# Own-token products of the second layer split by column sides into two PSUM banks; expert gathers wait for their own slot

## The chip, the cores and the metric

One Trainium2 chip; the program runs on all 8 cores (two dies of four). Each core has a matrix engine (TensorE, PE; its weight loads are listed as PEld), VectorE (DVE), ScalarE (ACT), GpSimd (POOL) and a queue that issues loads (SyncE, SP). The metric is device time in microseconds of the slowest core, as the median of several executions. Lower is better.

## The reference, cut to what matters

The reference is a two-layer transformer stack on 256 tokens of width 1024. The first layer (mixer, cross attention, gated feed-forward) is computed by every core for all tokens and lies ahead of everything below. In the second layer each core owns 32 tokens. The part that matters is its end, in float32:

```python
g = sigmoid(merge_logit)                         # (tokens, 2, 1024)
up = einsum('bsnc,ncd->bsnd', ys, w_branch)      # ys: the two attention outputs
h = h + (sum(g * up, axis=2)) @ w_out
u = rmsnorm_2(h, norm_ffn)
q = u @ peer_wq                                  # 8 heads x 2 lists x 128
s1, i1 = top_k(q1 @ subkeys[:, 0], 16)           # per head and list
s2, i2 = top_k(q2 @ subkeys[:, 1], 16)
idx, w = top 16 of the 256 sums s1 + s2          # 128 experts a token
h = h + sum_k w_k * gelu(u . peer_u[idx_k]) * peer_v[idx_k]
out = rmsnorm_2(h, norm_final)
```

## The kernel before, in words

**Layout of the own tokens.** A row of 1024 columns of the 32 own tokens is kept as four column quarters of 256, stacked over the 128 partitions (quarter n on partitions 32n to 32n+31). `own_chunk` (L892) multiplies one 128-row chunk of the contraction: four matmuls, one for each quarter, each with the same 128x32 stationary operand and 256 moving columns of the weight piece, into one accumulator in `acc`. Float32 shows in the trace as two records a matmul, so a chunk is eight records. Its last matmul raises `own_used`.

**Weights.** SP loads 60 pieces of 512 KB for these products, in the order of use, into places of SBUF that earlier pieces have left; `landings()` (L140) works out each piece's place and the count that frees it. The last eight pieces loaded wait for `own_used` 26 to 33. PE waits for a piece where it uses it (`own_piece`, L883).

**Products in order on PE** (L1356 to L1430): `branch(0)` of four chunks; `attended_T(1)`, the transpose of the second attention output; `branch(1)`; the merged rows transposed into one bank (`mT`); `wout` of eight chunks; the transposed sum (`xT2`); the query product, `query(0)` of eight chunks with the sum of squares (`ssum`) between; one chunk of `query(1)`; `lists(0)`, which turns the queries (`pqT`) and multiplies by the keys (`ps`); `expert_rows`; the other seven chunks of `query(1)`; `lists(1)`. Each step's whole result passes through DVE or ACT before PE's next step: L2561 (gate times product), L2562 (copy), L2565 (sum), L2461 (gain), L1874 and L1876 (ACT copies).

**Banks.** `jobs()` (L231) lists the uses of the four ring banks in order; a use waits until the use four places ahead of it has been read.

**Routing on DVE** (L2578 to L2640), for half h of the heads: `sixteen` finds the 16 best of each list with two rounds of MAX8, FIND_INDEX8 and MATCH_REPLACE8; the sums, 16 best again, and the expert numbers follow (L2632, which raises `routes`). The DVE sequence is half 0, the split of the rows (`expert_rows`, L2576), half 1, then the softmax weights.

**Gathers.** POOL waits until the last weight piece has been used (`through(pool, ("pq", 7), 1)`) and then for `routes`. It gathers token t's 128 rows of `experts` (8 KB each, 1 MB together) by an indirect DMA into slot t % 7 (L1940); from the eighth on it waits for `expert_used`, which PE raises when token t-7 is done. Six slots lie where the weight stream's places 0 to 11 were, slot 6 in places 12 and 13. For each token DVE takes the product with the token's row (L2653), ACT the gelu (L1891, L1892), and PE adds the 128 value rows (L1455).

Of the kernel before, what the change touches and what calls it, by code (L numbers as in the profile page):

```python
# [6 lines left out]
P = 128  # L7
# [223 lines left out]
def jobs():  # L231
# [110 lines left out]
    job(("ysT", 1), "ysT_ready")  # L342
    job(("mT",), "mT_ready")
    job(("xT2",), "u_ready")
    job(("ssum",), "rms_u")
    for h in range(2):
        job(("pqT", h), "pq_turned")
        job(("ps", h), "ps_copied")
        if h == 0:
            job(("xeR", 0), "xe_split")  # L350
            job(("xeR", 1), "xe_split")
    while len(out) % NB:
# [8 lines left out]
def build(nc, a):  # L361

    with ExitStack() as ctx:
# [21 lines left out]
        at += NFIX  # L385
        experts = [sb(f"experts{r}", at + r * 2 * DM, 2 * DM) for r in range(NUV - 1)]
        whole = sb("whole", at, 3 * NR * PC).rearrange("p (r n) -> p r n", r=3 * NR)
# [160 lines left out]

        experts.append(area[:, further_at:further_at + 2 * DM])
        assert pl.at <= AREA - -(-NOWN // 8) * 8  # L550
# [121 lines left out]
        def _(pe):  # L672
# [686 lines left out]

            branch(0)  # L1360
            attended_T(1, on)
            branch(1)


            b = bank(("mT",))
            for br in range(2):
                pe.wait_ge(S("merged"), br + 1)
                for h in range(2):
                    ins = mm(b[:, h * P:(h + 1) * P], mg[:, br, h * P:(h + 1) * P], ident, start=br == 0 and h == 0,
                             stop=br == 1 and h == 1)  # L1370
            done(ins, ("mT",))
            pe.wait_ge(S("mT_ready"), 1)
            pe.wait_ge(S("merge_sigmoid"), 2)
            for c in range(KC):
                own_chunk(acc[:, 0, 0, :], ("wout", 0), gT, c, KC - 1)


            pe.wait_ge(S("xo_added"), 1)
            quarters_T(("xT2",), xo)

# [4 lines left out]

            def query(h, first, last):

                for c in range(first, last):
                    own_chunk(acc[:, h, 1 - h, :], ("pq", 4 * h), uT, c, KC - 1)

            def expert_rows():


                pe.wait_ge(S("xe_ready"), 1)
# [7 lines left out]
            def lists(h):  # L1402

                pe.wait_ge(S("pq_rows"), h + 1)
                quarters_T(("pqT", h), pqr[:, h, :])
                pe.wait_ge(S("pq_turned"), h + 1)
                b = bank(("ps", h))
                for i in range(2):
                    j = 2 * h + i
                    for g in range(HG):  # L1410
                        ins = mm(b[g * TO:(g + 1) * TO, i * NKEY:(i + 1) * NKEY], qlist[:, j, g * TO:(g + 1) * TO],
                                 keys[:, 4 * g + j, :], start=True, stop=True)
                done(ins, ("ps", h))

            pe.wait_ge(S("u_ready"), 1)
            pe.wait_ge(S("merged"), 2)
            query(0, 0, 2)
            done(squares_sum(bank(("ssum",)), 1), ("ssum",))
            query(0, 2, KC)
            pe.wait_ge(S("ld_own_then_keys"), 32)  # L1420
            query(1, 0, 1)
            lists(0)
            expert_rows()
            query(1, 1, KC)
            lists(1)


            def spread_row(t):

                if t < 2:  # L1430
                    pe.wait_ge(S("pq_rows"), 2)
# [10 lines left out]
            spread_row(1)  # L1442
            for q in range(NB):
                _, sem, value = JOBS[len(JOBS) - NB + q]
                if sem != "pad_free":
                    pe.wait_ge(S(sem), value)
# [15 lines left out]
        def _(act):  # L1462
# [394 lines left out]
            root_ready()  # L1857
            act.wait_ge(S("xo_added"), 1)

# [11 lines left out]
            act.wait_ge(S("xe_ready"), 1)  # L1871
            for h in range(2):
                through(act, ("pq", 4 * h + 3), 1)
                link(A(pqr[:, h, :], acc[:, h, 1 - h, 0:QC], ACT.Copy, scale=rstd_u), "pq_rows")  # L1874
                b = got(act, ("pqT", h))[:, 0:2 * P].rearrange("p (k m) -> p k m", k=2)
                link(A(qlist[:, 2 * h:2 * h + 2, :], b, ACT.Copy), "pq_turned")  # L1876
                if h == 0:
                    for n in range(2):
                        b = got(act, ("xeR", n))[0:TO]
                        link(A(xrows[0:TO, n * 512:(n + 1) * 512], b, ACT.Copy), "xe_high")  # L1880
            for h in range(2):
# [12 lines left out]
            root_ready()  # L1894
            act.wait_ge(S("xo_added"), 2)
            squares(2)
# [5 lines left out]
        def _(pool):  # L1902
# [50 lines left out]
        def _(dve):  # L1953
# [603 lines left out]

            for br in range(2):
                dve.wait_ge(S("merge_sigmoid"), br + 1)
                through(dve, ("branch", 2 * br + 1), 1)  # L2560
                link(tt(mg[:, br, :], mg[:, br, :], acc[:, 1, br, 0:QC], ALU.mult), "merged")  # L2561
            link(V.tensor_copy(gT.rearrange("p q h t -> p h q t"),  # L2562
                               got(dve, ("mT",))[:, 0:QC].rearrange("p (h q t) -> p h q t", h=2, q=NQ)), "mT_ready")
            through(dve, ("wout", 3), 1)
            link(tt(xo, xo, acc[:, 0, 0, 0:QC], ALU.add), "xo_added")  # L2565
            link(with_gain(uT, ("xT2",), "g_ffn2"), "u_ready")
            dve.wait_ge(S("rms_u"), 1)
            link(V.reciprocal(rstd_u, rms_u))
            link(stt(out=xe, in0=xo, scalar=rstd_u, in1=O("gain_u"), op0=ALU.mult, op1=ALU.mult), "xe_ready")
# [10 lines left out]

            def sixteen(values, places, lists, n, source=None, sem="dve_step"):

                source = lists if source is None else source
# [6 lines left out]
                link(ins, sem)  # L2590
                for k in range(n):
                    ins = V.max(values[:, k, 8:16], lists[:, k, :])
# [20 lines left out]
            for h in range(2):  # L2613

                l, hh = slice(2 * h, 2 * h + 2), slice(h, h + 1)
                b = got(dve, ("ps", h))[:, 0:2 * NKEY].rearrange("p (k n) -> p k n", k=2)
# [5 lines left out]
                sixteen(best[:, hh], bestu[:, hh], cand, 1)  # L2622
                ts(partu[:, 0], bestu[:, h], 4, None, ALU.logical_shift_right)
# [129 lines left out]
def layout(inp):  # L2753
# [9 lines left out]
    def span(a, n=256):  # L2763
        return np.arange(a, a + n)
# [21 lines left out]
    def slot_rows(key):  # L2786
# [32 lines left out]
        if kind == "branch":  # L2819
            return two_chunks(f["w_branch_2"][0, i // 2][both], i % 2)  # L2820
        if kind == "wout":
            return two_chunks(f["w_out_2"][0], i)
# [3 lines left out]
        return two_chunks(f["peer_wq_2"][0][:, lists], i % 4)  # L2826

# [55 lines left out]
```

## Time and profile before

| What | Value |
|---|---|
| Median of 3 runs | 645.63 us (645.41 to 646.57) |
| The profiled execution's own time | 644.2 us |
| Its span, slowest core (3) | 642.4 us |
| Spans of the eight cores | 637.4 to 642.4 us |
| Busy: PE, DVE, ACT, POOL | 89%, 66%, 50%, 6% |
| Granted TensorE clock, core 3 | 0.913 mean |

The profile is one execution, core 3 unless another is named. A row of the timeline gives start, duration, engine, line and operation, and in brackets the engine's idle time before it and what ended that. Several records in sequence are merged into one row, whose duration runs from the first start to the last end. A row of the windows view gives the stretch, the busy time of each engine (with instructions), the granted clock as a share of full speed, the share of time in which the 16 DMA engines were busy, and the rate.

### The profile page before, as it was taken

Reading aid. Unit: us, or ns where it says so; the run is one execution under the profiler, and the core shown is the slowest. Engines: PE = TensorE matmul, PEld = TensorE weight load, DVE = VectorE, ACT = ScalarE, POOL = GpSimd, SP = SyncE. Lnnn points to the kernel's source line nnn. Section 1 sums busy time; section 2 is a strip of 40 time slices with the busy share of each in tenths; the row PEclk is TensorE's granted clock in tenths of the full one; section 3 lists DMA queues with packets and bytes.
Section 4 is the critical chain, followed back from the end, with each engine's and each line's share of the span. In section 5 each row is a group of like instructions: output and inputs, shape, how many; then the busy total and the mean of one; then the engine's idle time right before and its main releaser. Section 6 shows DMA issues by size and latency. Waiting matters only on the chain.

```text
span 642.4 us, 10995 instructions; the slowest of 8 cores (637.4 to 642.4 us)
## 1 busy us (share of the span) xinstructions
PE 571.5 (89%) x4270; PEld 470.4 (73%) x4270; DVE 425.4 (66%) x797; ACT 321.2 (50%) x582; POOL 38.9 (6%) x53
## 2 busy tenths in 40 slices
PE   2999999999997999999999999999999871977774
PEld 2989998998886789999999888888787530222221
DVE  3888678896586488988888754486743259533343
ACT  4877441685486577556655643386333511211112
POOL 1000000000000000000000000000000004332220
PEclk9999999999999999999999999999999995555555
DMA  8956658234534166977766678539859967999994
GB/s 230 299 170 197 201 194 227 67 123 140 195 103 162 34 191 238 311 275 266 267 229 197 193 244 289 192 102 313 275 171 295 330 221 228 340 345 333 345 345 167
DMA packets 36560, 145.27 MB, mean 226 GB/s; under 512 B 4120, under 2 KB 5528, under 8 KB 32284
## 3 DMA queue, kind: packets, MB, share of 16 engines
q1 hardware_dynamic: 29072, 105.40, 49.9%
q0 software_dynamic: 4752, 33.56, 15.3%
q10 hardware_dynamic: 2684, 5.61, 3.1%
q8 instruction: 34, 0.56, 0.3%
q14 instruction: 18, 0.15, 0.1%
HBM read 144.41 MB, written 1.19 MB: 227 GB/s over the span
## 4 chain that ended last, share of the span: by engine, by line
PE 64%; DVE 15%; DMA 13%; issue 4%; ACT 3%; DVEq 0%; ACTq 0%; POOLq 0%
PE ring L694 11%; PE ring L697 10%; PE ring L698 10%; DMA sb_experts<-experts,sb_area 10%; PE acc L694 6%; PE acc L698 6%; PE acc L697 6%; PE acc L896 3%; DMA sb_raw<-wstream 2%; PE ring L1455 1%; DVE sb_halves L2047 1%; PE acc L1435 1%; PE ring L1022 1%; DVE sb_XL L2003 1%; DMA sb_area<-x 1%
## 5 line engine op out<-in xcount | busy, mean ns | idle before, releaser
L1526 ACT ACTIVATE sb_halves<-sb_raw 128x1024 fp32r<-128x1024 f32 x132 | 137.0, 1059 | 105.3 <-PE ring L694 61.1
L2047 DVE TENSOR_TENSOR sb_halves<-sb_raw,sb_halves 128x1024 fp32r<-128x1024 f32 x132 | 157.4, 1223 | 42.8 <-ACT sb_halves L1526 40.9
L694 PE MATMUL ring<-sb_XH,sb_halves 128*128 128x256 f32 x544 | 155.4, 286 | 1.8 <-DVE sb_halves L2047 1.7
L697 PE MATMUL ring<-sb_XL,sb_halves 128*128 128x256 f32 x544 | 153.9, 283 | 0.0
L698 PE MATMUL ring<-sb_XH,sb_halves 128*128 128x256 f32 x544 | 153.8, 283 | 0.0
L694 PEld LDWEIGHTS ring<-sb_XH,sb_halves 128*128 128x128 f32 x544 | 104.3, 192 | 4.8 <-issue 4.6
L697 PEld LDWEIGHTS ring<-sb_XL,sb_halves 128*128 128x128 f32 x544 | 104.3, 192 | 0.0
L698 PEld LDWEIGHTS ring<-sb_XH,sb_halves 128*128 128x128 f32 x544 | 104.3, 192 | 0.0
L1435 PE MATMUL acc<-sb_xrows,sb_row_hot 64*128 64x512 f32 x64 | 38.5, 704 | 34.8 <-DVE sb_area L2653 31.4
L2653 DVE SCALAR_TENSOR_TENSOR sb_area<-sb_experts,acc 128x1024 f32<-128x1024 f32 x28 | 34.1, 1221 | 44.5 <-DMA sb_experts<-experts,sb_area 41.6
L1435 PEld LDWEIGHTS acc<-sb_xrows,sb_row_hot 64*128 64x128 f32 x64 | 16.1, 308 | 61.0 <-DVE sb_area L2653 41.3
L1891 ACT ACTIVATE sb_area<-sb_area 128x1 f32<-128x1 f32 x32 | 6.5, 202 | 71.7 <-DVE sb_area L2653 71.7
L694 PE MATMUL acc<-sb_halves,sb_hidh 128*128 128x512 f32 x88 | 34.9, 396 | 0.0
L697 PE MATMUL acc<-sb_halves,sb_hidh 128*128 128x512 f32 x88 | 34.8, 396 | 0.0
L698 PE MATMUL acc<-sb_halves,sb_hidl 128*128 128x512 f32 x88 | 34.8, 395 | 0.0
L694 PE MATMUL ring<-sb_halves,sb_XH 128*128 128x256 f32 x112 | 32.8, 293 | 0.2 <-DVE sb_area L2519 0.2
L1455 PE MATMUL ring<-sb_experts,sb_area 128*32 128x256 f32 x224 | 30.2, 634 | 3.0 <-ACT sb_area L1892 3.0
L694 PE MATMUL acc<-sb_halves,sb_XH 128*128 128x512 f32 (+1 forms) x80 | 30.9, 387 | 1.2 <-DVE sb_XL L2035 1.2
L697 PE MATMUL ring<-sb_halves,sb_XH 128*128 128x256 f32 x112 | 31.7, 283 | 0.0
L698 PE MATMUL ring<-sb_halves,sb_XL 128*128 128x256 f32 x112 | 31.6, 282 | 0.0
L1940 POOL DMA_INDIRECT sb_experts<-experts,sb_area x27 | 25.4, 942 | 77.4 <-PE ring L1455 48.1
L698 PE MATMUL acc<-sb_halves,sb_XL 128*128 128x512 f32 (+1 forms) x80 | 29.6, 369 | 0.0
(429 smaller groups left out, 971.7 us busy)
## 6 DMA issues: line engine op xcount, KB each, us to landing
sb_raw<-wstream SPq DMA_DIRECT2D x132, 512.0 KB, 5.1
sb_area<-wstream SPq DMA_DIRECT2D x46, 512.0 KB, 6.6
sb_whole<-wstream SPq DMA_DIRECT2D x14, 512.0 KB, 7.8
sb_area<-gains ACTq DMA_DIRECT2D x3, 512.0 KB, 4.9
sb_area<-mem SPq DMA_DIRECT2D x1, 1024.0 KB, 15.1
sb_area<-consts SPq DMA_DIRECT2D x1, 1024.0 KB, 8.3
relvec<-relrow ACTq DMA_DIRECT2D x1, 1024.0 KB
sb_keys<-keys ACTq DMA_DIRECT2D x1, 1024.0 KB, 11.0
```

The source lines that it names most:

```text
L694: ins = mm(out, w[0], x[0], start=first, stop=False)
L697: mm(out, w[0], x[1], start=False, stop=False)
L698: return mm(out, w[1], x[0], start=False, stop=last)
L896: ins = mm(out[n * TO:(n + 1) * TO, 0:QC], X[:, c // 2, c % 2, :], w[:, n * QC:(n + 1) * QC], start=c == 0, stop=c == last)
L1022: ins = mm(b[:, i * d:(i + 1) * d], attT[0:k, u % 2, (i * nk + j) * P:(i * nk + j + 1) * P], v, start=j == 0, stop=j == nk - 1)
L1435: ins = mm(acc[:, t % 2, h, :], row_hot[0:2 * TO, t % NPAIR, :], xrows[0:2 * TO, h * 512:(h + 1) * 512], start=True, stop=True)
L1455: ins = mm(ring[n * TO:(n + 1) * TO, 0, 0:QC], coef[:, t * TO:(t + 1) * TO], experts[t % NUV][:, at:at + QC], start=t == 0, stop=t == TO - 1)
L1526: A(hi[:, r, :], raw[:, r, :], ACT.Copy).then_inc(S("hi_ready"), 1)
L1891: link(A(gel[:, t:t + 1], act_sum[:, t:t + 1], ACT.Gelu))
L1940: G.indirect_dma_start(experts[t % NUV], None, a["experts"], bass.IndirectOffsetOnAxis(idx[:, t:t + 1], 0)).then_inc(S(f"gathered{t % NUV} ...
L2047: tt(lo[:, r, :], raw[:, r, :], hi[:, r, :].bitcast(F32), ALU.subtract).then_inc(S("lo_ready"), 1)
L2653: stt(out=product[:, t % 2, :], in0=experts[t % NUV][:, 0:DM], scalar=1.0, in1=accf[:, t % 2, :], op0=ALU.mult, op1=ALU.mult, accum_out=ac ...
```

## The change

**Products by sides.** A quarter's 256 columns are taken as two sides of 128, each in a ring bank of its own. `side_part` multiplies one side of one chunk (four matmuls of 128 columns). `both_sides` runs chunks with the two sides in turn; `side_by_side` runs all its chunks for side 0, hands that bank on, then all for side 1, and raises the chunks' `own_used` on side 1. `branch(1)`, `wout` and the first half of the query are computed so, and their readers on DVE and ACT work on 128 columns at a time. The rows of `w_out` and `peer_wq` are laid out on the host so that the first four chunks need only side 0 of their input. `attended_T(1)` moves ahead of `branch(0)`; all of the second half's query moves behind `expert_rows`.

**Gathers.** POOL no longer waits for the last weight piece; each of the first seven gathers waits until the last piece that lay in its slot has been used. The slots are taken in the order 1, 4, 2, 3, 5, 6, 0 of the places, for which `slot_clear` gives `own_used` 43, 42, 41, 48, 49, 54 and 60.

```diff
+EXPERT_SLOTS = (1, 4, 2, 3, 5, 0)
+NEXT_TO_LAST = 6
+def slot_clear(n):
+    slot = EXPERT_SLOTS[:NUV - 2] + (NEXT_TO_LAST,) + EXPERT_SLOTS[NUV - 2:]
+    return max(q - NSPLIT + 1 for q in range(NSPLIT, NPIECE) if LANDS[q][0] // 2 == slot[n])
...
+            def side_part(b, X, w, side, c, last):
+                for n in range(NQ):
+                    ins = mm(b[n * TO:(n + 1) * TO, 0:P], X, w[:, n * QC + side * P:n * QC + (side + 1) * P],
+                             start=c == 0, stop=c == last)
+                return ins
+            def both_sides(name, key, X, first, last, owed=False):
+                b = [bank((name, side)) for side in range(2)]
+                for c in range(first, last):
+                    w = own_piece(key, c)
+                    ins = side_part(b[0], X(c), w, 0, c, KC - 1)
...
+                    side_part(b[1], X(c), w, 1, c, KC - 1).then_inc(S("own_used"), 1)
+            def side_by_side(name, key, X, first, last):
+                b = [bank((name, side)) for side in range(2)]
+                w = {}
+                for side in range(2):
+                    for c in range(first, last):
+                        if side == 0:
+                            w[c] = own_piece(key, c)
+                        ins = side_part(b[side], X(c), w[c], side, c, last - 1)
+                        if side and c < last - 1:
+                            ins.then_inc(S("own_used"), 1)
+                    done(ins, (name, side))
+            attended_T(1, on)
             branch(0)
-            attended_T(1, on)
-            branch(1)
...
+            pe.wait_ge(S("ysT_ready"), 2)
+            side_by_side("branched", ("branch", 2), lambda c: ysT[:, 2 + c // 2, c % 2, :], 0, 4)
+            for side in range(2):
+                b = bank(("mT", side))
+                for br in range(2):
+                    pe.wait_ge(S("merged"), 2 + side if br else 1)
+                    ins = mm(b[:, 0:P], mg[:, br, side * P:(side + 1) * P], ident, start=br == 0, stop=br == 1)
...
+                done(ins, ("mT", side))
             pe.wait_ge(S("mT_ready"), 1)
...
+            both_sides("mixed", ("wout", 0), lambda c: gT[:, c % NQ, c // NQ, :], 0, NQ)
+            pe.wait_ge(S("mT_ready"), 2)
+            side_by_side("mixed", ("wout", 0), lambda c: gT[:, c % NQ, c // NQ, :], NQ, KC)
...
+            for side in range(2):
+                pe.wait_ge(S("xo_added"), side + 1)
+                side_T(("xT2", side), xo, side)
...
+            both_sides("query", ("pq", 0), u_chunk, 0, 2, owed=True)
             done(squares_sum(bank(("ssum",)), 1), ("ssum",))
...
+            both_sides("query", ("pq", 0), u_chunk, 2, NQ)
+            pe.wait_ge(S("u_ready"), 2)
+            side_by_side("query", ("pq", 0), u_chunk, NQ, KC)
             pe.wait_ge(S("ld_own_then_keys"), 32)
-            query(1, 0, 1)
-            lists(0)
+            for side in range(2):
+                pe.wait_ge(S("pq_rows"), side + 1)
+                side_T(("pqT", 0, side), pqr[:, 0], side)
+            for side in range(2):
+                pe.wait_ge(S("pq_turned"), side + 1)
+                done(scores(bank(("ps", 0, side))[:, 0:NKEY], side), ("ps", 0, side))
             expert_rows()
-            query(1, 1, KC)
-            lists(1)
+            later_query(0, KC)
...
-            through(pool, ("pq", 7), 1)
             for t in range(TO):
                 if t % NPAIR == 0:
                     pool.wait_ge(S("routes"), t // NPAIR + 1)
+                if t < NUV:
+                    pool.wait_ge(S("own_used"), slot_clear(t))
...
-                sixteen(top[:, l], topu[:, l], ps[:, l], 2, b, "ps_copied")
+                if h == 0:
+                    for side in range(2):
+                        one = slice(side, side + 1)
+                        b = got(dve, ("ps", 0, side))[:, 0:NKEY].unsqueeze(1)
+                        eight(top[:, one], topu[:, one], ps[:, one], 1, b, "ps_copied")
+                else:
+                    b = got(dve, ("ps", 1))[:, 0:2 * NKEY].rearrange("p (k n) -> p k n", k=2)
+                    eight(top[:, l], topu[:, l], ps[:, l], 2, b, "ps_copied")
+                next_eight(top[:, l], topu[:, l], ps[:, l], 2)
```

`eight` and `next_eight` are the first and the second half of the former `sixteen`. `scores` holds the four key products of one list, as `lists` did. `later_query` is `query(1)` with its eight chunks. The readers' lines that are left out are the former ones on 128 columns.

## Rows read from the trace of the kernel before

**Rows 1.** The chain of waits, its end: start, duration, what.

```profile
620.92 13.18 DMA sb_experts<-experts,sb_area
634.13 1.24 DVE sb_area L2653 x2
```

**Rows 2.** Windows view, around the end of the weight stream and in the gathers.

```profile
524.00:526.00 2.00, 1.62 (x32) 0.84 (x32) 1.86 (x8) 0.00 (x0) 0.00 (x0) 1.00 0.18 66
...
532.00:534.00 2.00, 2.00 (x4) 1.11 (x4) 1.93 (x12) 0.05 (x1) 1.46 (x3) 0.50 0.15 20
...
550.00:555.00 5.00, 5.00 (x29) 1.58 (x28) 2.46 (x4) 1.00 (x4) 2.02 (x3) 0.50 1.00 349
```

**Rows 3.** Timeline, DVE and POOL: routing of the halves and the first gather.

```profile
520.64 0.50 DVE L2585 MAX8 sb_area<-ring 128x8 f32<-128x128 f32 x2 [4.01 <-PE ring L1411]
...
522.37 0.49 DVE L2592 MAX8 sb_area<-sb_area 128x8 f32<-128x128 f32 x2
...
529.83 0.17 DVE L2632 TENSOR_TENSOR sb_area<-sb_area 128x16 uint32<-128x16 f32 x1
...
530.92 1.08 POOL L1940 DMA_INDIRECT sb_experts<-experts,sb_area  x1 [27.95 <-DVE sb_area L2632]
...
531.92 0.49 DVE L2585 MAX8 sb_area<-ring 128x8 f32<-128x128 f32 x2
```

**Rows 4.** Timeline, PE, from the end of branch(0) to the last query pieces.

```profile
504.12 0.33 PE L1324 MATMUL ring<-sb_fixc,sb_area 128*128 128x128 f32 x1
504.88 0.64 PE L896 MATMUL acc<-sb_whole,sb_area 128*32 128x256 f32 x8 [0.43 <-ACT sb_area L1830]
...
506.74 1.42 PE L1369 MATMUL ring<-sb_fixc,sb_area 128*128 128x128 f32 x8
508.75 0.64 PE L896 MATMUL acc<-sb_area 128*32 128x256 f32 x8 [0.58 <-DVE sb_area L2562]
509.20 2.77 PE L896 MATMUL acc<-sb_whole,sb_area 128*32 128x256 f32 x48
...
514.11 0.64 PE L896 MATMUL acc<-sb_area 128*32 128x256 f32 x8 [0.65 <-DVE sb_area L2461]
...
519.86 0.65 PE L1411 MATMUL ring<-sb_keys,sb_area 128*32 128x128 f32 x16 [0.53 <-ACT sb_area L1876]
...
524.38 0.64 PE L896 MATMUL acc<-sb_area 128*32 128x256 f32 x8 [0.86 <-DMA sb_area<-wstream]
```

**Rows 5.** Timeline, weight loads of the key products (128 moving columns).

```profile
519.86 0.38 PEld L1411 LDWEIGHTS ring<-sb_keys,sb_area 128*32 128x32 f32 x16 [0.77 <-ACT sb_area L1876]
```

**Rows 6.** Timeline, DVE and ACT: results of 128 and of 256 columns.

```profile
501.61 0.29 DVE L2129 TENSOR_TENSOR sb_area<-sb_area 128x128 f32<-128x128 f32 x1
...
504.54 0.28 ACT L1830 ACTIVATE sb_area<-ring 128x128 f32<-128x128 f32 x1 [1.48 <-PE ring L1324]
...
506.98 0.42 DVE L2561 TENSOR_TENSOR sb_area<-sb_area,acc 128x256 f32<-128x256 f32 x1 [2.20 <-PE acc L896]
```

**Rows 7.** Weight loads at L651 issued from 499 to 500 us, and their landing.

```profile
L651 SPq DMA_DIRECT2D sb_area<-wstream x1: 328/328/328, 499.1 to 499.1; - x1
...
DMA to landing us min/median/max: 14.8/14.8/14.8
```

**Rows 8.** Gathers: all to landing; sixth and seventh; the eighth's issue.

```profile
DMA to landing us min/median/max: 7.6/17.2/18.6
...
L1940 POOL DMA_INDIRECT sb_area<-experts,sb_area x1: 937/937/937, 538.3 to 538.3; - x1
...
DMA to landing us min/median/max: 18.2/19.0/19.8
...
549.21 0.94 POOL L1940 DMA_INDIRECT sb_experts<-experts,sb_area  x1 [9.96 <-PE ring L1455]
```

**Rows 9.** Timeline of core 1, PE: query(1) where it waits for pieces.

```profile
524.25 0.64 PE L896 MATMUL acc<-sb_area 128*32 128x256 f32 x8 [2.05 <-DMA sb_area<-wstream]
...
526.24 1.10 PE L896 MATMUL acc<-sb_whole,sb_area 128*32 128x256 f32 x8
```

More of the change, by code:

```diff
@@ L342, in jobs @@
     job(("ysT", 1), "ysT_ready")
-    job(("mT",), "mT_ready")
-    job(("xT2",), "u_ready")
-    job(("ssum",), "rms_u")
[L346 to L351, printed above, removed]
+    for side in range(2):
+        job(("branched", side), "merged", 1)
+    for side in range(2):
+        job(("mT", side), "mT_ready")
+    for name, sem in ((("mixed", 0), "xo_added"), (("mixed", 1), "xo_added"), (("xT2", 0), "u_ready"),
+                      (("xT2", 1), "u_ready"), (("query", 0), "pq_rows"), (("query", 1), "pq_rows")):
+        job(name, sem)
+    job(("ssum",), "rms_u")
+    for side in range(2):
+        job(("pqT", 0, side), "pq_turned")
+    for side in range(2):
+        job(("ps", 0, side), "ps_copied")
+    job(("xeR", 0), "xe_split")
+    job(("xeR", 1), "xe_split")
+    job(("pqT", 1), "pq_turned")
+    job(("ps", 1), "ps_copied")
     while len(out) % NB:
@@ L385, in build @@
         at += NFIX
-        experts = [sb(f"experts{r}", at + r * 2 * DM, 2 * DM) for r in range(NUV - 1)]
+        experts = [sb(f"experts{r}", at + r * 2 * DM, 2 * DM) for r in EXPERT_SLOTS]
         whole = sb("whole", at, 3 * NR * PC).rearrange("p (r n) -> p r n", r=3 * NR)
@@ new lines, in _, with side_T @@
+            pe.wait_ge(S("mT_ready"), 1)
+            both_sides("mixed", ("wout", 0), lambda c: gT[:, c % NQ, c // NQ, :], 0, NQ)
+            pe.wait_ge(S("mT_ready"), 2)
+            side_by_side("mixed", ("wout", 0), lambda c: gT[:, c % NQ, c // NQ, :], NQ, KC)
+            def side_T(name, src, side):
+                done(nc.tensor.transpose(bank(name)[:, 0:P], src[:, side * P:(side + 1) * P], ident), name)
+            for side in range(2):
+                pe.wait_ge(S("xo_added"), side + 1)
+                side_T(("xT2", side), xo, side)
@@ L1384, in squares_sum, with u_chunk, later_query @@
                 return mm(out[:, 0:1], O("same"), ss_u, start=True, stop=True)
-            def query(h, first, last):
+            def u_chunk(c):
+                return uT[:, c % NQ, c // NQ, :]
+            def later_query(first, last):
                 for c in range(first, last):
-                    own_chunk(acc[:, h, 1 - h, :], ("pq", 4 * h), uT, c, KC - 1)
+                    w = own_piece(("pq", 4), c)
+                    for n in range(NQ):
+                        ins = mm(acc[n * TO:(n + 1) * TO, 1, 0, 0:QC], u_chunk(c), w[:, n * QC:(n + 1) * QC],
+                                 start=c == 0, stop=c == KC - 1)
+                    ins.then_inc(S("own_used"), 1)
             def expert_rows():
-                pe.wait_ge(S("xe_ready"), 1)
+                pe.wait_ge(S("xe_ready"), 2)
                 for i in range(2):
@@ L1400, in expert_rows, with scores @@
                     done(ins, ("xeR", i))
[L1402 to L1413, printed above, removed]
+            def scores(b, j):
+                for g in range(HG):
+                    ins = mm(b[g * TO:(g + 1) * TO], qlist[:, j, g * TO:(g + 1) * TO], keys[:, 4 * g + j, :],
+                             start=True, stop=True)
+                    if g == j == 0:
+                        ins.then_inc(S("own_used"), 1)
+                return ins
@@ L1428, in spread_row @@
+            quarters_T(("pqT", 1), pqr[:, 1, :])
+            pe.wait_ge(S("pq_turned"), 3)
+            b = bank(("ps", 1))
+            for i in range(2):
+                ins = scores(b[:, i * NKEY:(i + 1) * NKEY], 2 + i)
+            done(ins, ("ps", 1))
             def spread_row(t):
                 if t < 2:
-                    pe.wait_ge(S("pq_rows"), 2)
+                    pe.wait_ge(S("pq_rows"), 3)
                 else:
@@ L1442, in _ @@
             spread_row(1)
[L1443 to L1444 removed]
+            for q in range(2 * NB):
+                _, sem, value = JOBS[len(JOBS) - 2 * NB + q]
                 if sem != "pad_free":
@@ L1871, in _ @@
             act.wait_ge(S("xe_ready"), 1)
[L1872 to L1880, printed above, removed]
+            for side in range(2):
+                link(A(pqr[:, 0, side * P:(side + 1) * P], got(act, ("query", side))[:, 0:P], ACT.Copy, scale=rstd_u), "pq_rows")
+            for side in range(2):
+                link(A(qlist[:, side, :], got(act, ("pqT", 0, side))[:, 0:P], ACT.Copy), "pq_turned")
+            for n in range(2):
+                b = got(act, ("xeR", n))[0:TO]
+                link(A(xrows[0:TO, n * 512:(n + 1) * 512], b, ACT.Copy), "xe_high")
+            through(act, ("pq", 7), 1)
+            link(A(pqr[:, 1, :], acc[:, 1, 0, 0:QC], ACT.Copy, scale=rstd_u), "pq_rows")
+            b = got(act, ("pqT", 1))[:, 0:2 * P].rearrange("p (k m) -> p k m", k=2)
+            link(A(qlist[:, 2:4, :], b, ACT.Copy), "pq_turned")
             for h in range(2):
```

69 lines of the change are left out of this document (35 added, 34 removed).

## The prediction, made before the changed kernel was run

> **What bounds the kernel now.** I read the chain of waits first, for what ends last: its last 80 us are transfers of experts, and the final pieces are a gather of 13.18 us, then DVE's product at 634.13 and the closing norm [rows 1]. Then the windows view. From 550 us the DMA engines are busy all the time at 349 GB/s, while between the weight stream's end at about 525 and the first gather's data at about 533 they are nearly idle (0.18 and 0.15 of the time, nothing between) [rows 2]. So the end is the moment when the gathers start plus a saturated transfer, and that gap of some 9 us is all that can be won here. Third, the timeline of DVE and POOL, for what ends the gap: POOL issues the first gather at 530.92, released by L2632, the expert numbers of half 0, which end at 530.00 [rows 3]. The last weight piece was used by about 526.3 (four chunks from 524.38, where PE had waited for a landing [rows 4]), so the old wait for it had ended. L2632 closes an unbroken DVE sequence from the MAX8 at 520.64 [rows 3], and that MAX8 had waited 4.01 us for PE. Fourth, PE's timeline back from there to the end of `branch(0)`: 16.5 us of matmul runs parted by hand-offs through DVE or ACT [rows 4]. What moves the first MAX8 moves the first gather, and the end with it.
>
> **Prices.** A full chunk, eight records of 256 columns, takes 0.43 us in a run: six take 2.77, of which about 0.21 is the drain, as one alone stands at 0.64 [rows 4]. A half group (eight records of 128 columns) is not in the trace of these products. Its nearest row is the key product, with the same 128*32 shape: sixteen records of 128 columns stand at 0.65 with the drain, so 0.22 for eight, and their loads take 0.38, so 0.19 [rows 4, 5]. I take 0.215, half a chunk; then two sides cost what a chunk did. A DVE or ACT result of 128 columns takes 0.29 or 0.28, against 0.42 for 256 [rows 6]; halving would give 0.21, no gain 0.42. A record with full 128*128 weights takes about 0.13 (eight in 1.42, less drain and one gap), and a hop between engines 0.05 to 0.13 (504.82 to 504.88, 520.51 to 520.64) [rows 3, 4, 6].
>
> The Trainium skill, page "TensorE: Matmul & The Clock Gate", section "Wait — 56ns, not 53.3ns?", speaks against this change: with hardware decode off, microcode spends about 62 ns on every matmul, whatever its width, and otherwise the floor is about 25 ns. By 62 ns an estimate for a half group would be 0.50 us, forty of them would add 11.4 us to what stands below, and the sum would read 653; the loads at 0.38 for sixteen [rows 5] say that no such bound holds here.
>
> **The change, step by step.** Times before are differences between starts in [rows 4].
>
> *Transpose of the second output ahead of `branch(0)`.* PE waited from 504.12 to 504.88 for the transpose and ACT's copy. Its input is ready (the last DVE result ends at 501.90 [rows 6]), so moving it up costs 0.13 of PE, and `branch(0)` hides ACT's copy. Side work starts at 504.24: 0.64 saved. If that cover went, the 0.43 of idle time [rows 4] would come back.
>
> *Second branch and merged rows*, 504.88 to 508.75, 3.87. After: eight half groups 1.72 (side 0 is gated under side 1), transposing side 0 0.52, drain 0.2, hop 0.1, copy 0.29, hop 0.05: 2.9. Side 1's transpose lies under the copy. 0.97 saved.
>
> *`wout`, sum, transpose, gain*, 508.75 to 514.11, 5.36. After: sixteen half groups 3.44, drain and hop 0.29, sum of side 1 0.29, gain of side 0 0.29, hops 0.09: 4.40. Side 0's sum and transpose lie under side 1's products; what is late next is DVE, which does the sum of side 1 before the gain. 0.96 saved.
>
> *Query half 0 to the first MAX8*, 514.11 to 520.64, 6.53. After: 3.44, sum of squares 0.2, drain and hop 0.32, ACT's two copies 0.28 each with 0.09 of hops, key product of one list 0.43, hop 0.12: 5.16. The chunk of `query(1)` that filled ACT's copies moves behind; it waits for pieces there anyway. 1.37 saved.
>
> *DVE.* The sum is 3.94 to the first MAX8. The first round then runs for one list after the other: 520.64 to 522.37 is 1.73 for two lists together [rows 3]; two chains of 0.29, 0.6 and hops are 1.94. Net 3.73, and the rest up to L2632 is the same work.
>
> *Gathers.* The first slots ask for counts up to 54, reached long before; the seventh asks for 60, the last piece, at about 526.4, while POOL reaches it some seven issues of 1.2 us later. Nothing is queued behind a wait that lasts. The old wait would now end about with `routes` (526.3 by both), so this part is worth between nothing and 0.5 us; I take nothing beyond keeping the 3.7. The extra wait instruction before an issue is 0 to 0.1.
>
> *Loads.* `own_used` of a side-by-side piece comes with side 1. Only the last load asks for such a count (33): 505.31 before, 505.32 after. The queue is deep, 14.8 us from issue to landing [rows 7], so nothing starves. The wider check of banks on PE, the host's layout and the split `merged` waits fall on work long done: nothing.
>
> *Half 1.* Its query waits for the last pieces, as before [rows 4], so its scores stay near 528.6, and DVE, done with half 0 by 528.2, waits a little. After 2.05 us of waiting core 1 shows chunks of 1.10 for 0.64 [rows 9]; at that pace add up to 1.2. MAX8 of half 1 then comes 2 to 3 us earlier than 531.92 [rows 3], and the eighth gather's issue at 546 to 547 instead of 549.21 [rows 8]. The DMA queue needs it by about 549.8: the seventh gather lands at 558.1 (538.3 plus 19.8), less 3.7, less the 4.6 that a gather spends outside its own transfer (7.6 for the quickest [rows 8], 3.0 to move 1 MB at 349 GB/s [rows 2]). It holds.
>
> **Sum.** 3.7 us off the start of the gathers and off the end. The profiled execution would go from 644.2 to 640.5; its span is 1.8 shorter than that time, and it stands 1.4 below the median of the runs. From the median, 645.63 - 3.7 = **641.9 us**. Bounds: half groups of 0.19 to 0.22 on forty of them, +1.0 to -0.2; results of 128 columns between halving and no gain, six on the path, +0.5 to -0.8. So a gain of 2.7 to 5.2.
>
> **Rivals.**
> *Pieces land late.* The query's eighth piece, with eight more issued after it, was issued at 499.1 and landed at 513.9 [rows 7]; by the steps above PE asks for it at 514.1. On core 3 that just holds. Core 1 waited 2.05 at its last pieces where core 3 waited 0.86 [rows 4, 9], so landings differ by about 1.2 between cores. If they decide on the slowest core, 1.2 or somewhat more comes off: a gain of 1.4 to 2.7, 643 to 644.2.
> *Given back by the gathers* (no change). If the eighth gather were issued after 549.8, the DMA queue would run dry. To give back all 3.7 it would have to be at 553.5, some 7 us later than worked out; a late half 1 alone would need its scores at 536 instead of 528.6. That gives 645.6.
> *Width does not pay* (slower). If a half group costs a chunk, each of the forty costs 0.215 more: +8.6 - 3.7, that is 650.5. From 0.31 a half group (3.7 over 40 above 0.215) the sign turns. Against it stands only the key product [rows 4, 5], a single short run. The page named above gives this one its reason.
> *More than 5 us*, if hops overlap better: 640.
>
> **How the numbers follow.** Forecast 0.66 (640.6 to 642.9), late pieces 0.16 (642.9 to 644.2), more 0.04, no change 0.08, slower 0.06. The range 640.6 to 644.2 takes in the first two, 0.82. Some 0.2%, 1.3 us, is what a measurement of this kernel can tell from no change; the late-piece case stays beyond it. Faster 0.66 + 0.16 + 0.04 = 0.86, same 0.08, slower 0.06.
>
> **What would show it.** Right: the first MAX8 some 4 us earlier against the end of `branch(0)`; runs of sixteen records of 128 columns at 0.43; POOL's first gather released by L2632 near 527; the idle stretch of the DMA engines down to about 5 us; the last gather's wait 3.7 earlier. Wrong: waits for `wstream` in the first half's query (late pieces); PE's runs in `wout` longer than 3.6 us (width); a gap in the DMA rate between 545 and 560 (given back); POOL's first gather released by PE (the new waits).

## The result and the profile after

The kernel after takes 651.51 us (median of 4 runs, 651.33 to 651.85) against 645.74 for the kernel before beside it (4 runs). The ratio is 1.0091, 95% interval 1.0078 to 1.0103: **slower by 5.8 us**, where 3.7 less was forecast. Some executions of a kernel run in a slower state, at a lower granted clock: medians take in all executions, ratios and their intervals only the others. The profiled execution took 651.51; its slowest core is 6, with a span of 649.7.

To compare kernels whose cores start at different moments I use one mark, POOL's clear of the coefficients (a MEMSET ahead of `branch(0)`'s end, 502.02 on core 3 of before). Times after the mark, over the eight cores:

| | first MAX8 | first gather issued | from there to the end |
|---|---|---|---|
| before | 18.61 to 18.63 | 28.9 | 109.2 to 111.6 |
| after | 22.9 to 25.4 | 33.5 to 35.9 | 110.1 to 112.5 |

The last column moves by about 1, the middle one by 4.5 to 7: the end follows the first gather, as [rows 1, 2] had it. So the question is what made the first MAX8 late. Timeline of DVE and POOL, core 6 after; these rows answer to [rows 3] and, the last one, to the eighth gather of [rows 8]:

```profile
526.72 0.30 DVE L2668 MAX8 sb_area<-ring 128x8 f32<-128x128 f32 x1 [5.68 <-PE ring L1472]
...
537.24 1.08 POOL L2017 DMA_INDIRECT sb_experts<-experts,sb_area  x1 [34.92 <-DVE sb_area L2726]
...
555.66 0.94 POOL L2017 DMA_INDIRECT sb_experts<-experts,sb_area  x1 [9.37 <-PE ring L1529]
```

DVE waited 5.68 us for PE, more than the 4.01 of before, and what ended POOL's wait were the expert numbers, no weight piece. Timeline of PE, core 6 after, which answers to [rows 4]. L1383 is `side_part`, L1423 the merged rows' transposes:

```profile
504.83 0.82 PE L1383 MATMUL ring<-sb_area 128*32 128x128 f32 x18
506.10 0.42 PE L1383 MATMUL ring<-sb_area 128*32 128x128 f32 x6 [0.45 <-issue]
506.45 1.16 PE L1423 MATMUL ring<-sb_fixc,sb_area 128*128 128x128 f32 x8
507.62 0.64 PE L1383 MATMUL ring<-sb_area 128*32 128x128 f32 x16
508.08 2.15 PE L1383 MATMUL ring<-sb_whole,sb_area 128*32 128x128 f32 x72
...
510.26 0.61 PE L1383 MATMUL ring<-sb_whole,sb_area 128*32 128x128 f32 x15
515.32 0.85 PE L1383 MATMUL ring<-sb_whole,sb_area 128*32 128x128 f32 x9 [4.44 <-issue]
...
517.45 1.08 PE L1383 MATMUL ring<-sb_area 128*32 128x128 f32 x16
...
523.24 0.51 PE L1383 MATMUL ring<-sb_whole,sb_area 128*32 128x128 f32 x7
524.36 0.30 PE L1383 MATMUL ring<-sb_whole,sb_area 128*32 128x128 f32 x1 [0.60 <-issue]
```

Three stops, of 0.45, 4.44 and 0.60, stand under "issue": PE waited for nothing that the profile shows. They fall inside a group: after 15 of the 24 records of three half chunks, and after 7 of the 8 of one, where the program has no wait at all. Ahead of them PE runs as priced: 72 records in 2.15.

The page has one more line that differs, in its parts 1 and 3 (PE had x4270, q8 34 packets and 0.56 MB before):

```profile
PE 577.8 (89%) x4430; PEld 478.9 (74%) x4430; DVE 426.4 (66%) x800; ACT 321.8 (50%) x584; POOL 39.4 (6%) x53
...
q8 instruction: 35, 0.57, 0.4%
```

160 matmul records and 160 weight loads came in, 320 instructions of PE, and the queue that carries instructions moved one packet of 16 KB more. The DMA view of core 6 after shows one such packet in 512 to 514, inside the long stop, beside weights that fill the DMA engines:

```profile
q1 hardware_dynamic: 188, 0.70, 97.6%
q8 instruction: 1, 0.02, 5.3%
```

Each packet's start and end stand in the trace. Against the ends of the stops, for three of the cores (us):

| core | packets of q8 | PE resumes (stop) |
|---|---|---|
| 0 | 510.92 to 512.38, 519.96 to 520.92 | 513.92 (3.35), 522.18 (1.83) |
| 3 | 503.31 to 504.23, 511.21 to 513.50, 521.20 to 522.68 | 505.75 (0.18), 514.96 (4.44), 524.01 (1.54) |
| 6 | 503.69 to 504.70, 512.35 to 514.04, 521.55 to 522.95 | 506.10 (0.45), 515.32 (4.44), 524.36 (0.60) |

All 21 such stops of the eight cores end 1.10 to 1.56 us after a packet of q8 has ended, and on each core one resumption follows the other after 8.1 to 9.2 us. Counted over PE's own list in the trace (matmul records, weight loads and PE's waits), each of the 21 stands ahead of instruction 7612, 7868 or 8124, on every core alike: 256 apart. That gives **theory F**: PE runs out of program. A packet carries a block of 256 instructions (124 matmul records with their weight loads and a few waits from the second stop to the third), and while weights saturate the DMA engines the next packet is usable only some 9 us after PE has entered the one before.

The Trainium skill, page "Runtime: NRT & Kernel Launch", section "Instruction fetch mechanics", says that an engine's program comes in 16 KiB blocks of 256 instructions, the next fetched while the current one runs, and that crossing a block is mostly hidden. The packets of 16 KB and the 256 instructions from stop to stop agree; that it is hidden does not hold here, by 0.18 to 4.44 us a stop.

The windows view of core 6 after shows a second effect, the granted clock (the last three columns are clock, DMA share and GB/s):

```profile
510.00:512.00 2.00, 0.87 (x32) 0.60 (x23) 0.29 (x1) 0.00 (x0) 0.00 (x0) 1.00 0.93 295
512.00:514.00 2.00, 0.00 (x0) 0.00 (x0) 0.00 (x0) 0.00 (x0) 0.00 (x0) 0.81 1.03 358
514.00:516.00 2.00, 0.68 (x16) 0.62 (x17) 0.00 (x0) 0.00 (x0) 0.00 (x0) 0.50 1.05 330
...
520.00:522.00 2.00, 2.00 (x44) 1.84 (x44) 0.65 (x2) 0.26 (x1) 0.00 (x0) 0.50 1.06 311
522.00:524.00 2.00, 1.75 (x35) 1.33 (x27) 0.00 (x0) 0.37 (x1) 0.00 (x0) 0.63 0.56 180
524.00:526.00 2.00, 1.38 (x27) 0.96 (x27) 0.00 (x0) 0.56 (x2) 0.00 (x0) 1.00 0.09 37
```

PE had been idle since 510.9 when the clock fell to its lower level (0.50, 1.2 GHz), and it ran at that level until about 523.5 (0.63 is the mean of 522 to 524): 16 half-width records took 1.08 at 517.45 and 0.64 at 507.62.

### The profile page after: what moved, and what is told of

Same layout as the page of the kernel before. It is cut to its first block, busy times and chain, and to the rows that moved or that the text cites. A ratio compares the mean times of both kernels' runs of the same rounds, so it can differ in the third digit from the quotient of the medians.

```text
span 649.7 us, 11339 instructions; the slowest of 8 cores (644.5 to 649.7 us)
## 1 busy us (share of the span) xinstructions
PE 577.8 (89%) x4430; PEld 478.9 (74%) x4430; DVE 426.4 (66%) x800; ACT 321.8 (50%) x584; POOL 39.4 (6%) x53
## 4 chain that ended last, share of the span: by engine, by line
PE 66%; DVE 14%; DMA 11%; issue 5%; ACT 3%; DVEq 0%; ACTq 0%; POOLq 0%
PE ring L713 11%; PE ring L716 11%; PE ring L717 11%; DMA sb_experts<-experts,sb_area 10%; PE acc L713 6%; PE acc L717 6%; PE acc L716 6%; PE ring L1383 2%; PE acc L915 2%; PE ring L1529 1%; PE acc L1509 1%; PE ring L1041 1%; DVE sb_XL L2080 1%; PE ring L1102 1%; DVE sb_halves L2124 1%
```

## The experiments

The letters in the expectations: **F** is the theory above. **W** says that the hand-offs by sides themselves wait or are slow, whatever the count of instructions. **P** stands for the prediction's own rivals, pieces that land late or a price of the half-width products. The kernels of each group ran on one chip, with the kernel before beside them.

### First group: one run each (before 644.53)

**narrow_only** is the kernel before with the twenty chunks of `branch(1)`, `wout` and `query(0)` as eight matmuls of 128 columns in place of four of 256, same bank, no hand-off changed.

```diff
+                    for n in range(NQ):
+                        for s in range(2):
+                            at = n * QC + s * P
+                            ins = mm(out[n * TO:(n + 1) * TO, s * P:(s + 1) * P], X[:, c // 2, c % 2, :], w[:, at:at + P],
```

> The kernel before, with each of the twenty chunks of branch(1), wout and query(0) as eight matmuls of 128 columns into the same bank; no hand-off and no wait is changed. Theory F (PE is short of instructions: they come in blocks of 256, and while the weight stream fills the DMA engines a block takes some 9 us to come): 320 more instructions are 1.25 blocks more, so PE stops in the middle of runs, with no landing and no semaphore before the stop, two times for 2 to 4.5 us between 505 and 525; the first gather at 538 to 542 instead of 530.9, the time 652 to 657. Rival W (the stops of the changed kernel are waits for a landing or a reader that the new order brings in): no such wait is added, so no gap, the time within 1 us of before. Rival P (records of 128 columns cost more): no gap, but runs longer by an even share, up to 8.6 us.

Measured 653.45, 8.9 above before: the added instructions alone cost more than the whole change. The stops are there, in chunks that have no hand-off (timeline of PE, core 1, the slowest):

```profile
505.33 0.67 PE L899 MATMUL acc<-sb_whole,sb_area 128*32 128x128 f32 x16 [0.43 <-ACT sb_area L1838]
...
510.46 2.87 PE L899 MATMUL acc<-sb_whole,sb_area 128*32 128x128 f32 x96
513.08 0.27 PE L899 MATMUL acc<-sb_area 128*32 128x128 f32 x1
515.76 1.10 PE L899 MATMUL acc<-sb_area 128*32 128x128 f32 x15 [2.41 <-issue]
...
518.83 1.11 PE L899 MATMUL acc<-sb_area 128*32 128x128 f32 x16 [0.65 <-DVE sb_area L2469]
...
525.73 0.73 PE L899 MATMUL acc<-sb_area 128*32 128x128 f32 x17 [1.47 <-issue]
```

Over the cores they sum to 2.4 to 4.0, somewhat less than I had expected, and the first MAX8 comes 24.4 to 26.7 after the mark, 5.8 to 8.1 later than before. So the stops are about half of the delay. For most of the rest PE ran at the lower clock, to which it fell on every core during the long stop or up to 2.6 us after it: 16 records took 1.11 at 518.83 and 0.67 at 505.33. On five cores instruction 8124 still starts within 1.5 us of its packet's end, so the packet set the pace there; on the other three it starts 1.7 to 2.5 us after, so the lower clock may have cost up to some 1 us by itself. W falls here: nothing in this kernel is handed on by sides. So does a price of the half-width records: 96 of them take 2.87 where 48 of 256 columns take 2.77 [rows 4].

**after_light** and **before_light** load only 256 of the 1024 columns of the last 16 pieces, all of `peer_wq` (128 KB each in place of 512), and use those for every quarter; three quarters of that matrix are left out.

```diff
-                sp.dma_start(unsplit(at), a["wstream"][q]).then_inc(S(landed), 16)
+                part = slice(0, QC if q >= 176 else PC)
+                sp.dma_start(unsplit(at)[:, part], a["wstream"][q][:, part]).then_inc(S(landed), 16)
```

> The changed kernel, with the last 16 weight pieces (both halves of the query) loaded in their first 256 columns alone, 128 KB instead of 512, and these columns used for all four quarters: it leaves out three quarters of peer_wq. The number of PE instructions stays. Theory F: the DMA engines are free from about 503, blocks of instructions come in some 5 us instead of 9; the stop of 4.4 us in wout falls to under 1.5 and the later one goes; first MAX8 at 516 to 519 (526.7 in the changed kernel), first gather at 526 to 529, the time 640 to 643. P: the same runs and the same stops, the time within 2 us of the changed kernel. W, if it is a landing: as F; if it is a reader: as P.

> The kernel before with the same lighter loads (the same three quarters of peer_wq left out). All theories: its first MAX8 and first gather stay within 1 us of 520.6 and 530.9, since neither waited for a landing, and the time within 1.5 us of before. With it the changed kernel under light loads shows what the hand-offs are worth when instructions come in time: by my sum 3 to 4 us.

Measured 644.16 and 646.25, the first 1.2 above what was expected and the second 1.7 above before; each is one run, and from the first gather to the end before_light took up to 113.5 us (111.6 before). With the same program, but DMA engines that are idle from 510 on (share 0.78 in 506 to 508, 0.67 in 508 to 510 and 0.00 in 510 to 512, core 2), the long stops are gone and six cores keep one of 0.18 to 0.61 us: the first MAX8 of after comes at 15.92 to 16.47 after the mark, that of before at 18.62 as ever. Timeline of PE, ACT and DVE, core 2 of after_light:

```profile
509.16 2.15 PE L1384 MATMUL ring<-sb_whole,sb_area 128*32 128x128 f32 x72
...
511.35 1.18 PE L1384 MATMUL ring<-sb_whole,sb_area 128*32 128x128 f32 x24
...
516.95 0.37 ACT L1948 ACTIVATE sb_area<-ring,sb_small 128x128 f32<-128x128 f32 x1 [1.68 <-PE ring L1384]
...
519.22 0.30 DVE L2669 MAX8 sb_area<-ring 128x8 f32<-128x128 f32 x1 [3.16 <-PE ring L1473]
```

The run at 511.35 is the one that in after is cut by 4.44 us; here its 24 records take 1.18 where 24 take 0.84 elsewhere, so some 0.3 is left of that stop. Against before_light the hand-offs are worth 2.15 to 2.70.

**after_shift** is the kernel after with 16 one-column matmuls (64 instructions, 32 records) ahead of the transpose of the second output.

```diff
+                for _ in range(16 if k else 0):
+                    mm(b[0:TO, 0:1], ident[:, 0:TO], ident[:, 0:1], start=True, stop=True)
```

> The changed kernel with 16 matmuls of one column (64 instructions, 32 matmul records) ahead of branch(0), whose result is overwritten. Theory F: each stop comes 32 records earlier in the program than in the changed kernel (the one in wout after about record 79 of the run that starts with wout instead of 111), at almost the same time of the clock; the total within 1.5 us of the changed kernel. W: the stops stay at the same place of the program. P: no change but 0.5 to 1 us for the extra matmuls.

Measured 651.12. Timeline of PE, core 3, the slowest:

```profile
505.37 0.82 PE L1385 MATMUL ring<-sb_area 128*32 128x128 f32 x18
506.82 0.31 PE L1385 MATMUL ring<-sb_area 128*32 128x128 f32 x3 [0.63 <-issue]
...
509.67 1.92 PE L1385 MATMUL ring<-sb_whole,sb_area 128*32 128x128 f32 x63
515.79 0.85 PE L1385 MATMUL ring<-sb_whole,sb_area 128*32 128x128 f32 x9 [4.20 <-issue]
```

The long stop stands after 16 + 63 = 79 records of `wout`, where it stood after 16 + 72 + 8 + 15 = 111: 32 records earlier, as many as were put in ahead. The first stop moved from 58 records of the second branch to 26. Counted from the start of PE's list, all 20 stops of the eight cores stand ahead of the same instructions as in after, 7612, 7868 and 8124, though 64 were put in ahead of them. A stop that goes with the position in the program belongs to the program's delivery, and to no operand, wait or piece. W and P fall.

### Second group: several runs each (before 646.34)

**after_halves** and **before_halves** load the last 28 pieces as two transfers of half the columns each.

```diff
-                sp.dma_start(unsplit(at), a["wstream"][q]).then_inc(S(landed), 16)
+                k = 2 if q >= 164 else 1
+                for i in range(k):
+                    part = slice(i * PC // k, (i + 1) * PC // k)
+                    sp.dma_start(unsplit(at)[:, part], a["wstream"][q][:, part]).then_inc(S(landed), 16)
```

> The kernel after, with the last 28 weight pieces loaded as two transfers of half the columns each (2 KB a row in place of 4 KB, the same bytes). Theory F with a queue: a block of PE's instructions takes some 9 us because its packets stand behind weight packets that the DMA engines have already taken up; with packets of half the size that wait is about halved (some 3 us less a block), the stops shrink from 4.4 and 0.6 us to below 1.5 in sum, and the time falls to 643 to 648. Theory F without that (the rate of bytes, not the size of a packet, decides): the stops stay, 650 to 653. Theory W (the hand-offs themselves are slow): no change, 651.

> The kernel before with the same half loads: the control for the loads themselves. Every theory: PE does not stop for instructions here with or without it, so 645 to 647; if the half loads cost the weight stream something, it shows here as a later first MAX8.

Measured 651.17 (ratio 1.0081, 1.0064 to 1.0098) and 646.38 (0.9993, 0.9978 to 1.0008). The stops stay, 4.44 again on core 4, the slowest (timeline of PE):

```profile
511.32 0.61 PE L1386 MATMUL ring<-sb_whole,sb_area 128*32 128x128 f32 x15
516.38 0.85 PE L1386 MATMUL ring<-sb_whole,sb_area 128*32 128x128 f32 x9 [4.44 <-issue]
```

Resumptions are 7.0 to 9.3 apart, against 8.1 to 9.2. So the idea that a block stands behind weight packets in proportion to their size fell; the half loads cost nothing either.

**after_lean** keeps the hand-offs by sides and drops two thirds of the added instructions: only the last two chunks of each product go by sides, the earlier ones run whole into a third bank. DVE and ACT take that bank in beside the split chunks (for `wout`, say, one sum of 256 columns first, then one of 128 for each side).

```diff
-            both_sides("mixed", ("wout", 0), lambda c: gT[:, c % NQ, c // NQ, :], 0, NQ)
+            whole_chunks(acc[:, 0, 0, :], ("wout", 0), merged_chunk, 0, NQ, 6)
...
-            side_by_side("mixed", ("wout", 0), lambda c: gT[:, c % NQ, c // NQ, :], NQ, KC)
+            whole_chunks(acc[:, 0, 0, :], ("wout", 0), merged_chunk, NQ, 6, 6)
+            side_by_side("mixed", ("wout", 0), merged_chunk, 6, KC)
...
+            through(dve, ("wout", 2), 1)
+            link(tt(xo, xo, acc[:, 0, 0, 0:QC], ALU.add))
```

> The hand-offs by sides with a third of the extra instructions: of the second branch, wout and the first query only the last two chunks go by sides into two banks, the earlier ones stay whole in a third bank and are added in ahead of them (beside the split chunks). Extra PE instructions 104 in place of 320, or 0.4 of a block of 256. Theory F: at some 9 us a block that is 3.7 us of fetching, less the 0.2 to 2 that the kernel before has to spare, against 2.2 to 2.7 saved at the hand-offs: PE's idle time put down to issue falls from 5 us to 1 to 2.5, and the time to 643.5 to 646.5. Theory W (a wait of the hand-offs, whatever the count of instructions): about 651.

> The same lean hand-offs with the half loads of the other two kernels. Theory F with a queue: no stops, and the 2.2 to 2.7 us of the hand-offs come off: 642.5 to 644, faster than the kernel before. Theory F without it: as the lean kernel, 643.5 to 646.5.

Measured **643.72, ratio 0.9965 (0.9954 to 0.9975)**, faster than both kernels; with the half loads 643.29, 0.9961 (0.9950 to 0.9973), the same. The first MAX8 comes at 16.01 after the mark on five cores (16.06, 16.20 and 16.74 on the others), the first gather at 26.5 to 27.3. Timeline of core 4, the slowest:

```profile
508.51 2.34 PE L1392 MATMUL acc<-sb_whole,sb_area 128*32 128x256 f32 x40
...
515.63 1.06 PE L1383 MATMUL ring<-sb_area 128*32 128x128 f32 x32
516.99 0.67 PE L1446 MATMUL ring<-sb_fixc,sb_area 128*128 128x128 f32 x2 [0.30 <-issue]
...
518.31 0.30 DVE L2690 MAX8 sb_area<-ring 128x8 f32<-128x128 f32 x1 [1.03 <-PE ring L1484]
...
528.82 1.08 POOL L2030 DMA_INDIRECT sb_experts<-experts,sb_area  x1 [25.75 <-DVE sb_area L2748]
...
547.23 0.94 POOL L2030 DMA_INDIRECT sb_experts<-experts,sb_area  x1 [9.37 <-PE ring L1542]
```

The 0.30 at 516.99 stands at the same place on every core (0.27 to 0.30) and ends with no packet (core 4's end at 513.09 and 519.93); there PE waits for the first side's sum on DVE. The block stops ahead of the first MAX8 are gone but for 0.20 on core 1. Theory F had left room for 1 to 2.5 us of them: blocks came quicker here than 9 us, the first two packets of this stretch 6.3 to 8.6 apart.

### Third group: several runs each (before 652.0 on this chip)

**slots_only** is before with `EXPERT_SLOTS`, `slot_clear` and the seven slot waits of the change alone.

```diff
-            through(pool, ("pq", 7), 1)
...
+                if t < NUV:
+                    pool.wait_ge(S("own_used"), slot_clear(t))
```

> The kernel before with the gathers' slot waits alone (the order of the slots and the seven waits of the change in place of the one wait for the last piece). The prediction's step: the first gather stays released by the expert numbers, 28.9 us after POOL clears the coefficients, and the time stays, 0 to 0.5 us off: 645 to 646. A rival, that the old wait held the gather: it comes earlier by more than 0.3.

Measured 652.38, ratio 1.0005 (0.9989 to 1.0022); the first gather at 28.86 to 28.87 after the mark. This part does nothing.

**turn_first** is before with one line moved.

```diff
+            attended_T(1, on)
             branch(0)
-            attended_T(1, on)
```

> The kernel before with the transpose of the second output moved ahead of the first branch, alone. No instruction is added on PE. Forecast of the step 0.64, seen 0.48 in the light-load run: the first MAX8 comes 18.0 to 18.2 us after POOL clears the coefficients (18.62 before), the time 0.4 to 0.7 off. If theory F sees the blocks at their margin already, it comes less early, by up to that 0.5.

Measured 650.91, 0.9987 (0.9971 to 1.0003): by time alone not told from no change. The trace tells it: the first MAX8 at 18.12 to 18.13 on every core, 0.50 earlier, and the first gather 0.50 earlier on seven of the eight.

**lean_one** and **lean_three** are the lean kernel with the last one or the last three chunks by sides.

```diff
-            side_by_side("mixed", ("wout", 0), merged_chunk, 6, KC)
+            side_by_side("mixed", ("wout", 0), merged_chunk, 7, KC)
```

> The lean hand-offs with only the last chunk by sides: 56 extra PE instructions in place of 104. Less lies beside the first side's result: 0.22 us of products in place of 0.43 at each of three hand-offs, so the first MAX8 at 16.3 to 16.8 after the mark (16.01 with two chunks), the time within 0.8 us of the lean kernel, no stop for instructions.

> The lean hand-offs with the last three chunks by sides: 152 extra PE instructions, 0.6 of a block. Theory F as the lean run leaves it (blocks came there 6.3 to 8.6 us apart; this kernel wants one about every 6.3): stops put down to issue of 0.5 to 3 us come back on some cores, and the first MAX8 at 16 to 19 after the mark with a spread between the cores; the time 643.5 to 646.5. Theory W (half-width hand-offs as such): like the lean kernel on all cores, 643.7.

Measured 649.81 (0.9974, 0.9957 to 0.9991) and 649.74 (0.9965, 0.9942 to 0.9987). With one chunk the first MAX8 comes at 17.02 on all cores, a little later than I had put it: PE waits 0.74 ahead of the query's transpose on every core, in place of 0.30 with two. With three it spreads from 15.99 to 16.77, and stops come back on cores 1 and 5. Timeline of PE, core 1 of lean_three, where a packet of q8 had ended at 510.56:

```profile
511.05 0.38 PE L1429 MATMUL ring<-sb_fixc,sb_area 128*128 128x128 f32 x1
512.05 1.39 PE L1429 MATMUL ring<-sb_fixc,sb_area 128*128 128x128 f32 x11 [0.62 <-issue]
```

Put in order of the added PE instructions, the first MAX8 after the mark reads:

| added | kernel | first MAX8 | stops |
|---|---|---|---|
| 0 | before | 18.62 | none |
| 56 | lean_one | 17.02 | none that ends with a packet |
| 104 | after_lean | 16.01 to 16.74 | 0.20 on one core |
| 152 | lean_three | 15.99 to 16.77 | 0.62, 0.35 on two cores |
| 320 | narrow_only (no hand-off by sides) | 24.4 to 26.7 | 2.4 to 4.0 |
| 320 | after | 22.9 to 25.4 | 4.5 to 6.5 |

## Why the prediction was wrong

**What bounds the kernel, and what moves the end.** Right. The first gather came 4.5 to 7.0 later in after and the time went up by 5.8; in the lean kernel it came 2.4 earlier on most cores and the time fell by 2.3 (0.0035 of 646).

**The step that failed** is in *Prices*: "I take 0.215, half a chunk; then two sides cost what a chunk did." As the duration of a record that was right: nine half groups took 2.15 with the drain, 0.217 each. But it costed 160 more matmul records and as many weight loads at nothing, because it asked only how long PE works on them. They are also bytes to be fetched, over the DMA engines that the weight stream holds at a share of about 1.0 until 524. *Loads* has the same hole: "nothing starves" looked at weights, and the queue that starved carries the program.

The price, from rows: in after_light, core 2, PE needs about 4.5 us from the place of the first stop (507.3) to that of the second (511.8). In after, core 6, the same way took 9.2 (506.10 to 515.32). The next block took 9.04 in after (515.32 to 524.36) and 4.8 in after_light. In after most of this is work at the lower clock, as PE at half pace used up 8.4 of the 9.04, and only 0.60 is a stop. It was the fetch that cost even so. On the three cores of after whose clock was low for only 3.4 us the last stop is 1.83 to 2.53, on the five where it was low for 6.8 to 10.2 us it is 0.25 to 1.54, and the block takes 8.1 to 9.1 us on both. On all eight cores the first MAX8 comes 2.36 or 2.37 us after the last resumption.

**The hand-offs.** Against the forecast, measured where instructions come in time (core 2 of after_light, differences of starts): transpose ahead of `branch(0)` 0.48, and 0.50 by itself, for 0.64; second branch and merged rows 0.85 for 0.97; `wout` to gain 0.54 for 0.96; query to MAX8 0.83 for 1.37. In sum 2.70 for 3.94. The mechanism is there and the terms are too large. One reason shows: ACT's copies with a scale take 0.37 for 128 columns (at 516.95), not the 0.28 that I took from [rows 6]. Another is what was left of the stops, some 0.3 at 511.35. The rest was not taken apart.

**DVE.** The first eight per list was put at 0.21; from the first MAX8 to the first gather it is 10.5 in the lean kernel and 10.28 before, so 0.2.

**Gathers.** Nothing expected, nothing found in slots_only. The eighth gather was forecast at 546 to 547; it came at 547.23 in the lean kernel (549.21 before) and, with everything late, at 555.66 in after.

**Rivals.** *Width does not pay* gave 650.5, near the 651.5 measured, but that is chance, as its mechanism is not there: 72 half-width records in 2.15 with the drain are 30 ns each at most, half of what 256 columns take (48 in 2.77 [rows 4]). The Trainium skill, page "TensorE: Matmul & The Clock Gate", section "Wait — 56ns, not 53.3ns?", puts 62 ns on a matmul with hardware decode off; the 30 ns lie under it, so that price does not bind here. *Pieces land late* did not show: no wait of the first half's query names `wstream`. *Given back by the gathers* did not show either, as from the first gather to the end little moved. None of the rivals held the program itself to be late.

**What stays open.** That PE stops at the end of a block of 256 instructions, and goes on once the packet with the next has come, is shown. What sets the time of a packet is not: smaller weight packets hardly shortened it, and when the request goes out can't be seen. The weight stream is not all of it. From PE's start on instruction 7612 to the end of the packet with 7868 it is 6.6 to 7.9 us in after, 4.4 to 5.7 in before under the same stream, and 3.0 to 4.1 in after_light. The room that before has can be counted: its instruction 7612 starts 3.15 to 4.91 us after its packet's end and 7868 4.51 to 5.83 after, where stops end after 1.10 to 1.56. In the lean kernel the two start 1.2 to 2.4 after, so it has next to no room left.

## What to carry to other kernels

Count the instructions that an edit adds, not only their durations: in this stretch, where weights saturate the DMA engines, waiting for a block of PE's program cost up to 4.44 us a time, and splitting a matmul in two doubles its share of it. An idle time under "issue" inside a group without waits, ending 1.1 to 1.6 us after a packet of the instruction queue, is the sign. Split only as much as covers the hand-off (here the last two chunks of eight) and leave the rest whole.

## What the runs showed of the hardware

In after, core 6, the granted clock fell to its lower level (0.81 in 512 to 514, 0.50 from 514 on) once PE had stood still from 510.9, and was back at 1.00 in 524 to 526, after PE had run nearly without a gap from 515.32. In narrow_only, core 3, it fell at 515.31, when PE had already gone on at 512.68. A stop of PE thus makes the work behind it slower too, 1.08 for 16 half-width records in place of 0.64, though in after that lay within the next fetch.

Half-width records cost half: from start to start 27 ns each in a run of 72 at the full clock (508.08 to 510.04, core 6 of after), against 54 for 256 columns (48 from 509.20 to 511.79, core 3 of before). And the queue that feeds PE's program takes only 0.4% of the DMA engines' time by the page; the share says nothing of the delay that it can set.
